# Shifting the projections by one place against the state groups of an S5 branch

## The diff under test

On TensorE each group's inputs come behind the projection of the same step instead of ahead of it, its outputs a step later, and the last outputs behind the projection gs2. Query sums and query rows stay in their steps. VectorE makes the rest of a weight tile in the first group too, one tile ahead of before.

```diff
-            states_in(0)
             for c in range(NS):
-                if c:
-                    states_out(c - 1)
+                if c >= 2:
+                    states_out(c - 2)
                 if 1 <= c <= HEADS:
                     q_sum(c - 1)
                 project(BESIDE[c], h)
                 if c >= QROWS:
                     q_row(c - QROWS)
-                if c + 1 < NS:
-                    states_in(c + 1)
-            states_out(NS - 1)
+                states_in(c)
+            states_out(NS - 2)
             for n in range(NS - QROWS, HEADS):
                 q_row(n)
 
             for name in AFTER:
                 if name[:3] != "glu":
                     project(name, h)
+                    if name == AFTER[0]:
+                        states_out(NS - 1)
                     continue
...
                     TT(st[:, k, :], psum[:, bk, :], tab, ALU.mult).then_inc(S("xs_read"), 1)
-                if c:
-                    low_after(TILE[BESIDE[c - 1]])
+                low_after(TILE[BESIDE[c]])
```

## The computation

```python
proj = h @ w_in
u, q, k, v, f_logit, g_ssm, g_att = jnp.split(proj, IN_SPLITS, axis=-1)
# s5_branch, 32 groups of 64 states
xr = jnp.einsum('blgh,gph->blgp', ug, br)
xi = jnp.einsum('blgh,gph->blgp', ug, bi)
_, _, sr, si = lax.associative_scan(_complex_affine_combine, (lr, li, xr, xi), axis=1)
y = (jnp.einsum('blgp,ghp->blgh', sr, c_re) - jnp.einsum('blgp,ghp->blgh', si, c_im))
y = gelu(y + d_skip * u)
val, gate = jnp.split(y @ w_glu, 2, axis=-1)      # val * sigmoid(gate)
# attention: q and k are normed by head
y = x32 * lax.rsqrt(jnp.mean(x32 * x32, axis=-1, keepdims=True) + EPS)
merged = sigmoid(g_ssm) * y_ssm + sigmoid(g_att) * y_att
```

## Baseline

| | |
|---|---|
| median of 3 runs | 3240.05 us (3239.52 to 3242.59) |
| profiled execution | 3241.85 us, span 3240.0 us |
| granted TensorE clock, mean | 0.993 |
| TensorE (PE) busy | 3171.5 us, 98% |
| VectorE (DVE) busy | 2060.2 us, 64% |
| ScalarE (ACT) busy | 1248.9 us, 39% |
| chain that ended last | PE 91%, DVE 6%, ACT 1%, issue 1% |

### Its profile

How to read it: one execution, slowest core, us unless ns; L and a number is a source line. 1 busy time by engine, 2 the same in 40 slices (tenths; PEclk the granted TensorE clock), 3 DMA queues, 4 the chain that set the end, 5 groups by cost and what they waited for, 6 DMA issues and landing times.

```text
span 3240.0 us, 37547 instructions
## 1 busy us (share of the span) xinstructions
PE 3171.5 (98%) x14084; PEld 2513.9 (78%) x14084; DVE 2060.2 (64%) x3455; ACT 1248.9 (39%) x2295; POOL 425.9 (13%) x186
## 2 busy tenths in 40 slices
PE   8999999999999999999999999999999999999999
PEld 7877778878778656767778888888888888888887
DVE  7678354367898899546646896777761455555554
ACT  4365222233223322235433335999982211111111
POOL 0000000014132000000002444333334000000000
PEclk9999999999999999999999999999999999999999
DMA  5243324332242454221122444676867555555553
GB/s 211 59 126 124 102 71 146 121 109 95 72 155 84 143 172 134 72 79 52 59 91 95 133 139 137 176 206 193 219 177 231 205 187 190 188 189 190 187 190 115
DMA packets 285845, 455.77 MB, mean 141 GB/s; under 512 B 148952, under 2 KB 156248, under 8 KB 285280
## 3 DMA queue, kind: packets, MB, share of 16 engines
q1 hardware_dynamic: 150560, 409.84, 37.9%
q10 hardware_dynamic: 135104, 43.52, 6.0%
HBM read 372.01 MB, written 81.26 MB: 140 GB/s over the span
## 4 chain that ended last, share of the span: by engine, by line
PE 91%; DVE 6%; ACT 1%; issue 1%; DMA 0%; POOL 0%; ACTq 0%; DVEq 0%
PE psum L644 91%; DVE wl L1489 1%; ACT wh L1077 1%; DVE yb L1701 0%; DVE psum L1865 0%; DVE trig L1584 0%; DVE lb L1692 0%; DVE st L1942 0%; DVE cs L1699 0%; DVE y L1703 0%; DVE trig L1587 0%; DVE trig L1586 0%; DVE trig L1589 0%; DVE trigw L1588 0%; DVE trigw L1585 0%
## 5 line engine op out<-in xcount | busy, mean ns | idle before, releaser
L644 PE MATMUL psum<-h_hi,wh 128*128 128x512 f32 x2144 | 857.0, 400 | 32.7 <-DVE h_lo L1633 13.2
L1489 DVE TENSOR_TENSOR wl<-ring,wh 128x1024 fp32r<-128x1024 f32 (+2 forms) x322 | 375.7, 1171 | 747.4 <-ACT wh L1077 746.4
L644 PE MATMUL psum<-h_lo,wh 128*128 128x512 f32 x2144 | 849.2, 396 | 0.0
L644 PE MATMUL psum<-h_hi,wl 128*128 128x512 f32 x2144 | 849.2, 396 | 0.0
L1077 ACT ACTIVATE wh<-ring 128x1024 fp32r<-128x1024 f32 (+2 forms) x492 | 504.6, 1027 | 813.5 <-PE psum L644 789.3
L2235 POOL TENSOR_TENSOR wl<-ring,wh 128x1024 fp32r<-128x1024 f32 x170 | 423.0, 2489 | 1784.3 <-ACT wh L1077 1784.3
L644 PEld LDWEIGHTS psum<-h_hi,wh 128*128 128x128 f32 x2144 | 406.4, 190 | 133.1 <-issue 40.6
L644 PEld LDWEIGHTS psum<-h_hi,wl 128*128 128x128 f32 x2144 | 405.8, 189 | 95.8
L644 PEld LDWEIGHTS psum<-h_lo,wh 128*128 128x128 f32 x2144 | 406.3, 190 | 88.5 <-issue 1.7
L644 PE MATMUL psum<-ews_hi,wh 128*128 128x512 f32 x1024 | 404.1, 395 | 0.7 <-ACT ga L1456 0.7
L644 PE MATMUL psum<-ews_hi,wl 128*128 128x512 f32 x1024 | 404.0, 395 | 0.0
(11 more groups left out here) (384 smaller groups left out, 3776.6 us busy)
## 6 DMA issues: line engine op xcount, KB each, us to landing
ring<-tables SPq DMA_DIRECT2D x256, 512.0 KB, 3.6
acts_scratch<-ga SPq DMA_DIRECT2D x128, 256.0 KB, 2.2
gates_scratch<-stage ACTq DMA_DIRECT2D x8, 4096.0 KB, 26.2
abuf<-acts_scratch SPq DMA_DIRECT2D x128, 256.0 KB, 3.8
gbuf<-gates_scratch SPq DMA_DIRECT2D x128, 256.0 KB, 4.0
ring<-w_up SPq DMA_DIRECT2D x44, 512.0 KB, 3.6
ring<-w_modb SPq DMA_DIRECT2D x32, 512.0 KB, 3.6
ring<-w_moda SPq DMA_DIRECT2D x16, 512.0 KB, 5.6
```

The source lines that it names most:

```text
L644: return nc.tensor.matmul(out, lhsT, rhs, start=first, stop=last, **kw)
L1489: TT(wl, slot(t, 0, size[t]), wh.bitcast(F32), ALU.subtract).then_inc(S("low_by_ve"), 1)
```

## Forecast, written ahead of the run

The prediction took TensorE to bound the stretch, with the number of matmuls unchanged. Waits summed to 18.7 us lost against 4.4 gained, 14.3 us slower, giving 3254 us, range 3247 to 3260.

## Measured

New time over old: 1.0069, so slower.

The changed kernel took 3262.64 us (median of 6, 3262.25 to 3265.47) against 3239.78 us before (median of 6): 22.9 us more, ratio 1.0069, 95% interval 1.0056 to 1.0082. The forecast was 3254, range 3247 to 3260. The profiled execution took 3262.37 us, span 3260.5 us, mean granted clock 0.989 against 0.993.

A forecast was written before the change was run, and what follows sets the result against it.

The forecast's parts named there:

- The start: Outputs of group 0: their 3.24 us idle time and stretching go, less 1.6 us waiting for ScalarE's square; 3.1 us gained.
- The wait for the root: Query row 0 waits for the reciprocal, 3.3 us of work behind group 9 on VectorE: 3.9 us lost.
- The waits in the loop: Query rows 2 to 5 wait for the bank read by VectorE's previous-step query product: 1.3 us each, about 5.9 with group 12's skip.
- The row of head 7 and the projection gs3: Row 7 waits for the product ending group 15, 5.5 us; gate projection 3 for row 5's bank, 3.4 us.
- The sum: Over the TensorE stretch, matmul count stays and only waits count: 18.7 us lost, 4.4 gained, 14.3 us slower.
- the wait of 1.3 us: TensorE's other idle time in the kernel before, claimed to go with the change: 1.3 us gained.
- The other side: Bank and root waits find enough slack, only waits at the start and in the middle go: 3236 us; chance 0.03 faster.

## Afterwards

### Why the prediction had the side and the places right and the size wrong

**The main cause.** The change delays VectorE's work on each state group by a projection against TensorE, but leaves the query rows, which need that work, in their old steps. TensorE then stands still for the reciprocal of the query roots (4.63 us), for the bank that a query product of VectorE frees (1.18, 0.65 and 1.24 us in three steps of the loop, 4.57 us behind it), and for the bank that gs3 needs (3.47 us), 15.7 us in all. Behind each of these waits its clock is low for a while, and this makes the loss greater than the waits. Moving only the rows one step later gave 3249.77 us, 7.9 us above the kernel before instead of 22.9. Moving the last outputs back as well gave 3243.98 us, ratio 1.0002 (0.9993 to 1.0012), which is no measurable loss.

**The start: right, 0.8 us short.** Forecast was a gain of 3.1 us, since two projections instead of one stand over VectorE's first group, less a wait of 1.6 us for a query's square. The wait came, 1.68 us. To the inputs of group 2 the kernel before took 22.5 us (1141.27 to 1163.73) and the changed one 25.2 (1138.95 to 1164.11), which holds one projection (5.7 us) and one query sum (1.0 us) more: 3.9 us gained.

**The wait for the root: right, 0.7 us short.** Forecast 3.9 us, measured 4.63. The term was built on a group that VectorE starts right behind its inputs. In the changed kernel it starts group 9 about 0.8 us after its inputs are done:

```profile
1237.39 0.63 PE L644 MATMUL psum<-stacked,mapw 96*128 96x512 f32 x2
...
1238.81 2.48 DVE L1942 TENSOR_TENSOR st<-psum,statew 128x512 f32<-128x512 f32 x4
```

VectorE is still at group 8, which holds the skip of 0.7 us, and with the change these inputs come 9.5 us behind those of group 8, as no query sum stands between them. In the kernel before they came 10.6 us behind, and VectorE waited for them.

**The waits in the loop: right as a mechanism, with less idle time than told.** Forecast were 5.9 us over four steps; 3.1 us of idle time came, in three of them. The rest of it was eaten by slow outputs: with 4.7 us instead of 3.0 from start to start, TensorE comes to the row so late that it has less to wait for. From the inputs of group 11 to those of group 15, the four steps of the forecast, the changed kernel took 49.6 us (1266.51 to 1316.10), and four such steps without a wait take 43.0 (10.74 each, as from 1272.28 to 1283.02 before): 6.6 us, near the forecast. With the clock held up by filled waits the four places took 1.35, 2.0, 1.35 and 1.4 us, 6.1 in all.

**The row of head 7 and the projection gs3: right.** Forecast 5.5 and 3.4 us, measured 4.57 and 3.47. The first is smaller for the same reason, slow outputs ahead of it: with the waits filled, that place lasted 5.8 us.

**The step that failed: a wait was priced at its own length.** The sum took the matmuls behind each wait at full clock. They were not: behind the 4.6 us waits the granted clock was 0.50, that is 1.2 of 2.4 GHz, the row took 2.04 us instead of 1.12, the outputs 5.30 instead of 3.60, the projection gs2 7.33 us from start to start instead of 5.68. With each wait filled by matmuls of no use the clock stayed at 1.00 and the kernel took 3254.45 us, 12.6 above the kernel before instead of 22.9. So this term is worth 10.3 us by the distances of the times, and 8.4 us by the traces, in which the stage (projection q0 to the first matmul of glu0) took 203.6 us instead of 212.0. It is what parts the forecast of +14.3 from the measured +22.9. It stood in the first row that the prediction used: outputs that took 5.14 us behind 3.24 us of idle time, where others took 3.70. The prediction booked these 1.4 us as a gain where the wait went, and not as a cost where new waits came.

The Trainium skill, in "TensorE: Matmul & The Clock Gate", Part 1, says that the slow clock is the state at rest and that activity releases it, and that it knows two levels, 1.2 and 2.4 GHz. The traces here agree: 0.50 in the stretch behind each wait of over 4 us, 1.00 with the same wait filled.

**The rest agrees in part by luck.** Without the clock's part the change cost 12.6 us, near the forecast of 14.3, but two misses offset each other there. The places of waiting lasted about 20.7 us with the clock up, where 18.7 were forecast. And the gains came to about 7.0 us instead of 4.4: 3.9 at the start, and 3.1 in the middle, where the wait of 1.3 us took slow outputs with it, which the prediction didn't count. The two leave 13.7 us, about 1 us more than was measured; this remainder is not explained. The slow outputs in the kernel before:

```profile
1260.30 5.40 PE L644 MATMUL psum<-turned,outw 128*128 128x512 f32 x8 [1.29 <-DVE turned L1959]
```

**The other side.** It was held possible that the waits for bank and root would find enough slack not to bite, and a faster kernel had a chance of 3 in 100. The rows of the kernel before left none: TensorE came to a query row 8.9 us after a group's inputs, and VectorE's product was ready after 10.2. That comparison, of when each engine comes to the meeting point, was what gave the right side.

### What to carry to other kernels

When one stream of work is shifted against another, look at every operation that was left in its place: each product that it reads and each buffer whose reader has moved is now one step nearer, and the order of the banks counts as a dependence as much as the data. Compare, for each meeting, the time at which either engine comes to it, from rows. And price a wait on TensorE as the wait plus what the slow clock makes of the matmuls behind it: here 4.6 us of idle time cost about 3 more (row, inputs and outputs 0.9, 0.5 and 1.7 us), and a wait of 1.2 us was followed by outputs 1.2 us longer. The rows behind old waits in the trace of before show such a cost ahead of time: outputs of 5.14 us behind 3.24 us of idle time, and of 5.40 behind 1.29, where others took 3.60. It isn't a fixed sum, as the second point below shows.

### What the runs showed of the hardware that was not expected

- Matmuls of no use made the kernel faster: 80 of them, put where TensorE waited, brought 8 to 10 us, as the clock stayed at its upper level (1.00 where the changed kernel had 0.83 in 20 us).
- A wait of 2 us brought the clock down in one trace and not in another. With the rows one step later TensorE waited 2.04 us ahead of outputs that then ran at a granted clock of 1.00; with the last outputs moved back as well it waited 2.03 us at the same place and the clock was 0.50 for the next 6.3 us:

```profile
1262.90:1266.20 3.30, 3.19 (x9) 1.51 (x9) 3.20 (x7) 0.00 (x0) 0.00 (x0) 1.00 0.00 0
```

```profile
1264.70:1271.00 6.30, 6.24 (x9) 2.63 (x9) 6.20 (x11) 0.00 (x0) 0.00 (x0) 0.50 0.00 0
```

  The outputs took 3.1 us from start to start in the one and 6.2 in the other. The runs of the second of these kernels lie at 3239.3 to 3239.9 us (3 of 10) and from 3242.3 to 3245.8 (7 of 10), which would fit such a wait that costs 3 us in some executions and nothing in others. That was not tested, and the kernel before spreads as widely (3239.15 to 3244.58 us). The Trainium skill says, in "TensorE: Matmul & The Clock Gate", Part 1, that the gate's looks at TensorE's activity run on a clock of their own and don't start with the kernel; by that the same wait could end either way. No run here shows those looks; the two traces above would fit them.
- The part of the kernel outside this stage took between 3048.5 and 3052.8 us over the six profiled executions, with the same code. A gain of 4 us in the stage can't be read from four runs of the whole.
